# Differential keys projected already transposed, in groups of four tiles, and kept as fp32 in two row halves

**Profiler page.** How to read it: one execution, slowest core, us unless ns; L and a number is a source line. 1 busy time by engine, 2 the same in 40 slices (tenths; PEclk the granted TensorE clock), 3 DMA queues, 4 the chain that set the end, 5 groups by cost and what they waited for, 6 DMA issues and landing times.

```text
span 532.7 us, 8427 instructions; the slowest of 8 cores (526.4 to 532.7 us)
## 1 busy us (share of the span) xinstructions
PE 512.7 (96%) x2523; PEld 418.6 (79%) x2523; DVE 310.9 (58%) x501; ACT 267.4 (50%) x489; POOL 82.8 (16%) x113
## 2 busy tenths in 40 slices
PE   5999899999999999999799989999999999999995
PEld 4887787877878888886687878888888888888884
DVE  2687766743743433364877776756466574467514
ACT  4768426573452222224677756756827447056511
POOL 1024433422321221100022332100000000000001
PEclk8899899999999999999999999999999999999998
DMA  7979425343211111201100087729666566755602
GB/s 207 309 194 314 130 68 196 94 154 123 83 47 46 44 46 56 79 0 45 35 2 2 1 230 245 239 84 329 174 195 179 184 192 173 202 176 176 200 30 79
DMA packets 36613, 71.43 MB, mean 134 GB/s; under 512 B 4181, under 2 KB 7765, under 8 KB 36570
## 3 DMA queue, kind: packets, MB, share of 16 engines
q1 hardware_dynamic: 36570, 70.89, 43.3%
HBM read 69.83 MB, written 1.05 MB: 133 GB/s over the span
## 4 chain that ended last, share of the span: by engine, by line
PE 86%; DMA 4%; DVE 2%; issue 2%; ACT 2%; SPq 2%; POOL 0%; DVEq 0%; POOLq 0%; ACTq 0%
PE ps L1375 24%; PE ps L1377 24%; PE ps L1376 24%; PE ps L1507 4%; PE ps L1532 3%; DMA wkv_raw<-w_vd 2%; PE ps L1516 2%; PE ps L1420 1%; DMA xt_raw<-xt 1%; SPq L473 1%; PE ps L1505 1%; DMA ring_raw<-w_out 1%; DVE wkv_lo L995 1%; PE ps L1603 1%; PE ps L1461 1%
## 5 line engine op out<-in xcount | busy, mean ns | idle before, releaser
L1375 PE MATMUL ps<-wkv_hi,xt_hi 128*128 128x512 f32 x256 | 103.2, 403 | 2.2 <-DVE wkv_lo L995 2.2
L1377 PE MATMUL ps<-wkv_hi,xt_lo 128*128 128x512 f32 x256 | 100.3, 392 | 0.0
L1376 PE MATMUL ps<-wkv_lo,xt_hi 128*128 128x512 f32 x256 | 100.1, 391 | 0.0
L1166 DVE SCALAR_TENSOR_TENSOR ring_lo<-ring_raw,columns,ring_hi 128x512 fp32r<-128x512 f32 x96 | 66.0, 748 | 15.2 <-ACT ring_hi L793 15.2
L1375 PE MATMUL ps<-ring_hi,h_hi 128*128 128x512 f32 x176 | 69.0, 392 | 0.0
L1377 PE MATMUL ps<-ring_hi,h_lo 128*128 128x512 f32 x176 | 68.6, 390 | 0.0
L1376 PE MATMUL ps<-ring_lo,h_hi 128*128 128x512 f32 x176 | 68.5, 389 | 0.0
L793 ACT ACTIVATE ring_hi<-ring_raw,columns 128x512 fp32r<-128x512 f32 x96 | 61.9, 720 | 9.6 <-DMA ring_raw<-w_gu 9.6
L1057 DVE TENSOR_TENSOR keys<-ps,keys 64x512 fp32r<-64x512 f32 x32 | 22.1, 690 | 72.6 <-ACT keys L714 72.4
L1375 PEld LDWEIGHTS ps<-wkv_hi,xt_hi 128*128 128x128 f32 x256 | 48.2, 188 | 14.7 <-issue 5.4
L1377 PEld LDWEIGHTS ps<-wkv_hi,xt_lo 128*128 128x128 f32 x256 | 48.2, 188 | 10.6
(11 more groups left out here) (165 smaller groups left out, 872.5 us busy)
## 6 DMA issues: line engine op xcount, KB each, us to landing
ring_raw<-w_gu SPq DMA_DIRECT2D x88, 256.0 KB, 3.2
ring_raw<-w_down SPq DMA_DIRECT2D x44, 256.0 KB, 3.6
xn_sb<-xn SPq DMA_DIRECT2D x17, 512.0 KB, 4.7
xt_raw<-xt SPq DMA_DIRECT2D x14, 512.0 KB, 3.5
ring_raw<-w_out SPq DMA_DIRECT2D x12, 256.0 KB, 7.4
own_raw<-w_dq SPq DMA_DIRECT2D x8, 256.0 KB, 8.1
own_raw<-w_qa SPq DMA_DIRECT2D x8, 256.0 KB, 9.0
wkv_raw<-w_kd SPq DMA_DIRECT2D x8, 256.0 KB, 5.4
```

What stands on the lines that cost most here:

```text
L1166: dve.scalar_tensor_tensor(lo, raw, gain, hi.bitcast(F32), ALU.mult, ALU.subtract).then_inc(tail_split, 1)
L1375: pe.matmul(to, a_hi, b_hi, start=first, stop=False)
L1376: pe.matmul(to, a_hi, b_lo, start=False, stop=False)
L1377: return pe.matmul(to, a_lo, b_hi, start=False, stop=last)
```

**Timings so far.**

| what | value |
|---|---|
| time, median of 3 runs (lowest to highest) | 533.39 us (532.87 to 534.12) |
| the profiled execution: span of its slowest core, core 0 | 532.7 us |
| spans of the 8 cores | 526.4 to 532.7 us |
| TensorE matmul busy, share of the span | 512.7 us, 96% |
| VectorE, ScalarE, GpSimd busy | 310.9, 267.4, 82.8 us |
| share of the chain of waits on TensorE | 86% |
| bytes moved, mean rate | 71.43 MB, 134 GB/s |
| mean granted TensorE clock of core 0 | 0.987 |

**Computes.**

```python
h = rms_norm(x, norm_mix_pre[l])
proj = h @ w_in[l]
qa, ka, va, qd, kd, vd = jnp.split(proj, IN_SPLITS, axis=-1)
...
out_a = swa_sink_attention(qa, ka, va, swa_sinks[l])
qd = apply_rope(qd.reshape(b, s, 2 * DIFF_HEADS, HEAD_DIM), cos, sin)
kd = apply_rope(kd.reshape(b, s, 2 * DIFF_HEADS, HEAD_DIM), cos, sin)
vd = vd.reshape(b, s, DIFF_HEADS, DIFF_V_DIM)
...
out_b = diff_attention(qd, kd, vd, lam, subln_g, lambda_init)
mixed = jnp.concatenate([out_a, out_b], axis=-1) @ w_out[l]
x = x + rms_norm(mixed, norm_mix_post[l])
h = rms_norm(x, norm_ffn_pre[l])
f = (jax.nn.silu(h @ w_gate[l]) * (h @ w_up[l])) @ w_down[l]
x = x + rms_norm(f, norm_ffn_post[l])
```

**Patch.** The keys of the differential part are projected with the weights as the stationary operand, so that they come out with dimensions on partitions and 512 tokens (a group of four tiles) in the free dimension: four banks per group, each of 128 dimensions, with the weight's columns reordered on the host so that a bank holds the same half of four maps. The rotary turn is then four VectorE products per pair of banks against a table of cosines and sines with tokens in the free dimension, which is first multiplied by the tokens' RMS factors; these factors go to DRAM and come back as a row spread over all partitions. GpSimd adds, and ScalarE stores the results as fp32 into rows 0 to 63 or 64 to 127. A score unit is two fp32 matmuls over 64 rows each, one in the lower and one in the upper half of the array, into two banks; the masks of both banks come before them. The queries are kept once in each row half. The keys' transposes, `hi_k`, `lo_k` and the second split are gone. The keys of the first group are projected first of all, then the sliding-window keys and values, then the queries. The memory map and the PSUM banks are rearranged, and the DMA scratch area is smaller. The diff, cut to its core:

```diff
-    keys = sb("keys", [P, TILES, MAPS, P], 66 * KB, F32R)
-    values = sb("values", [P, TILES, DW], 130 * KB)
-    qs = sb("qs", [P, 2, 2, MAPS, P], 162 * KB, F32R)
...
+    keys = sb("keys", [P, TILES // 4, DH, 4 * P], 66 * KB)
+    values = sb("values", [P, TILES, DW], 98 * KB)
+    qs = sb("qs", [P, 2, MAPS, P], 130 * KB)
...
+    xt_hi = sb("xt_hi", [P, KC, GT], 138 * KB, F32R)
+    xt_lo = sb("xt_lo", [P, KC, GT], 154 * KB, F32R)
+    xt_raw = sb("xt_raw", [P, KC, GT], 154 * KB)
+    turns = sb("turns", [P, 2, 4, GT], 170 * KB)
+    rope_k = sb("rope_k_sb", [P, 2, GT], 186 * KB)
+    rstd_row = sb("rstd_row", [P, GT], 190 * KB)
...
+    def key_rows(r, e):
+        return HD * (e ^ r % 2)
...
+            load_kvw(0)
             sp.dma_start(columns[:, :], columns_in).then_inc(gains_loaded, 16)
...
+            load_x(0, 0)
+            for c in range(1, KC):
+                load_kvw(c)
+                load_x(0, c)
+            for c in range(KC):
+                sp.dma_start(kva_raw[:, c, :], w_kva_in[c]).then_inc(kva_loaded[c], 16)
+            sp.dma_start(halo_raw[:, :, :], halo_in.rearrange("p (c n) -> p c n", c=KC)).then_inc(halo_loaded, 16)
+            load_xn(0)
+            load_xn(1)
+            sp.dma_start(rope[:, :, :], rope_in.rearrange("j p n -> p j n")).then_inc(rope_loaded, 16)
+            sp.dma_start(rope_q[:, :, :], rope_q_in.rearrange("s p n -> p s n")).then_inc(rope_q_loaded, 16)
+            for u in range(KC):
                 load_own(u)
+                if u == 2:
+                    load_xn(2)
             for u in range(KC, OWN_UNITS):
                 load_own(u)
...
+            for c in range(KC // 2):
+                load_kvw(KC + c)
+            load_xn(3)
+            load_xn(4)
+            for c in range(KC // 2, KC):
+                load_kvw(KC + c)
...
+            write_row(0)
+            load_x(1, 0)
+            load_x(1, 1)
+            load_row(0)
+            load_xn(5)
...
+            def write_row(g):
+                sp.wait_ge(rstd_ready, rows_through(g))
+                sp.dma_start(rstd_line[g].rearrange("(p j) -> p j", p=P), rstd[:, PER_GROUP * g:PER_GROUP * (g + 1)])\
+                    .then_inc(line_written, 16)
+            def load_row(g):
+                sp.wait_ge(line_written, 16 * (g + 1))
+                if g >= 1:
+                    sp.wait_ge(rope_k_made, 2 * g)
+                sp.dma_start(rstd_row[:, :], rstd_line[g:g + 1, :].broadcast_to([P, GT])).then_inc(row_loaded, 16)
...
+            def k_sums(g):
+                for p in range(2):
+                    pool.wait_ge(k_parted, 2 * g + p + 1)
+                    pool.tensor_tensor(turns[:, p, 0, :], turns[:, p, 0, :], turns[:, p, 1, :], ALU.subtract)\
+                        .then_inc(k_summed, 1)
+                    pool.tensor_tensor(turns[:, p, 2, :], turns[:, p, 2, :], turns[:, p, 3, :], ALU.add)\
...
-            def hi_k(i):
-                j = job_of(i)
-                act.wait_ge(rope_turned, j + 1)
-                src = ps[:, turn_bank(j), :].rearrange("p (j n) -> p j n", n=P)
-                for e in range(2):
-                    last = act.activation(keys[0:HD, POS[i], e::2, :], src[e * HD:(e + 1) * HD], ACT.Copy)
-                last.then_inc(turned_hi, 1)
...
+            def store_keys(g, p):
+                for z in range(2):
+                    act.wait_ge(k_summed, 4 * g + 2 * p + z + 1)
+                    for r in range(4):
+                        src = turns[QUARTER * r:QUARTER * (r + 1), p, 2 * z, :].rearrange("p (a n) -> p a n", a=2)
+                        row = key_rows(g // 2, r % 2) + QUARTER * z
+                        last = act.activation(keys[row:row + QUARTER, g // 2::2, 2 * p + r // 2,
+                                                   (g % 2) * 2 * P:(g % 2 + 1) * 2 * P], src, ACT.Copy)
+                    last.then_inc(k_stored, 1)
...
+            def rope_table_of(g):
+                dve.wait_ge(rope_k_loaded, 16 * (g + 1))
+                dve.wait_ge(row_loaded, 16 * (g + 1))
+                for a in range(2):
+                    table = rope_k[:, a, :].rearrange("p (j n) -> p j n", n=P)
+                    dve.tensor_tensor(table, table, rstd_row[:, :].rearrange("p (n j) -> p j n", n=P), ALU.mult)\
+                        .then_inc(rope_k_made, 1)
+            def part_keys(g, p):
+                dve.wait_ge(k_projected, 2 * g + p + 1)
+                dve.wait_ge(rope_k_made, 2 * g + 2)
+                if g == 0:
+                    dve.wait_ge(own_projected, JOBS)
                 else:
-                    dve.tensor_copy(swa_kt[:, j - 4, :], ps[:, turn_bank(j), 0:P]).then_inc(turned_read, 1)
-            def lo_k(i):
-                j = job_of(i)
-                dve.wait_ge(turned_hi, 2 + i + 1)
-                src = ps[:, turn_bank(j), :].rearrange("p (j n) -> p j n", n=P)
-                for e in range(2):
-                    last = dve.tensor_tensor(keys[HD:P, POS[i], e::2, :], src[e * HD:(e + 1) * HD],
-                                             keys[0:HD, POS[i], e::2, :].bitcast(F32), ALU.subtract)
-                last.then_inc(turned_read, 1)
+                    dve.wait_ge(k_stored, 4 * (g - 1) + 2 * p + 2)
+                low, high, cos, sin = ps[:, 2 * p, :], ps[:, 2 * p + 1, :], rope_k[:, 0, :], rope_k[:, 1, :]
+                dve.tensor_tensor(turns[:, p, 0, :], low, cos, ALU.mult)
+                dve.tensor_tensor(turns[:, p, 1, :], high, sin, ALU.mult)
+                dve.tensor_tensor(turns[:, p, 2, :], high, cos, ALU.mult)
+                dve.tensor_tensor(turns[:, p, 3, :], low, sin, ALU.mult).then_inc(k_parted, 1)
...
+            def first_keys(c):
+                blocks = [slice(b * P, (b + 1) * P) for b in range(BLOCKS_K)]
+                pe.wait_ge(kvw_hi_done, c + 1)
+                pe.wait_ge(xt_hi_done, c + 1)
+                for b in range(BLOCKS_K):
+                    pe.matmul(ps[:, b, :], wkv_hi[:, 0, c, blocks[b]], xt_hi[:, c, :], start=(c == 0), stop=False)
+                pe.wait_ge(kvw_split, c + 1)
+                for b in range(BLOCKS_K):
+                    pe.matmul(ps[:, b, :], wkv_lo[:, 0, c, blocks[b]], xt_hi[:, c, :], start=False, stop=False)
+                pe.wait_ge(xt_split, c + 1)
+                for b in range(BLOCKS_K):
+                    last = pe.matmul(ps[:, b, :], wkv_hi[:, 0, c, blocks[b]], xt_lo[:, c, :], start=False, stop=(c == KC - 1))
+                    if c == KC - 1 and b % 2 == 1:
+                        last.then_inc(k_projected, 1)
+            def project_keys(g, first, end):
+                for c in range(first, end):
+                    pe.wait_ge(xt_split, KC * g + c + 1)
+                    for b in range(BLOCKS_K):
+                        if c == 0 and b % 2 == 0:
+                            pe.wait_ge(k_parted, 2 * (g - 1) + b // 2 + 1)
+                            if g >= 2:
+                                pe.wait_ge(swa_read, 2 * GROUP * (g - 2) + GROUP)
+                        of = slice(b * P, (b + 1) * P)
+                        last = product(ps[:, b, :], wkv_hi[:, 0, c, of], wkv_lo[:, 0, c, of], xt_hi[:, c, :], xt_lo[:, c, :],
+                                       c == 0, c == KC - 1)
+                        if c == KC - 1 and b % 2 == 1:
+                            last.then_inc(k_projected, 1)
...
             def score(k, unit, m, half_):
                 s, head = slot_of(k), k // 2
                 b = score_bank(unit)
+                masked = s == 0 or half_ == 1
                 if unit >= 3:
                     pe.wait_ge(exped, unit - 2)
+                if masked:
+                    for n in range(2):
+                        pe.matmul(ps[:, b + n, :], mask_rows[:, 2 * s + n, :], mask_keys[:, :], start=True, stop=False)
                 for n in range(2):
-                    pos = HALF * half_ + 4 * n
-                    masked = s == 0 or half_ == 1
-                    if masked:
-                        pe.matmul(ps[:, b + n, :], mask_rows[:, 2 * s + n, :], mask_keys[:, :], start=True, stop=False)
-                    for a in range(2):
-                        last = pe.matmul(ps[:, b + n, :].rearrange("p (a n) -> p a n", n=P), qs[:, s, a, 2 * head + m, :],
-                                         keys[:, pos:pos + 4, 2 * head + m, :], start=(a == 0 and not masked), stop=(a == 1))
+                    row = key_rows(n, m)
+                    last = pe.matmul(ps[:, b + n, :], qs[row:row + HD, s, 2 * head + m, :],
+                                     keys[row:row + HD, 2 * half_ + n, head, :], start=not masked, stop=True)
                 last.then_inc(scored, 1)
...
+            for c in range(KC):
+                first_keys(c)
+            for n in range(3):
+                own_kva(n)
+            for u in range(OWN_UNITS):
                 own(u)
...
+            middle = KC // 2
+            for g in range(GROUPS - 1):
+                if g == 1:
```

(277 more changed lines are left out.)

678 lines of the change are left out of this document (224 added, 454 removed).

**After the run.** The kernel now needs 6.0% more time.

The changed kernel took 566.33 us (median of 6, 564.40 to 568.03) against 533.39 us before: the ratio is 1.060, interval 1.056 to 1.065, so 33 us slower.

What follows compares the result with a forecast made beforehand. TensorE was taken to bound the kernel nearly everywhere; -7 (transposes) + 4 (scores) - 4 (start) - 3 (seam) = -10 to -11 us, with 1 us back for key-path waits, gave 523 us, 80% range 514 to 532.

Steps and rivals of the forecast that it cites:

- the last term of the sum: In the new key path: waits there were to give 1 us back against the gains.
- The keys' transposes: On TensorE's chain: 16 tiles of four transposes at 0.44 us a tile go, saving 7.0 us.
- The scores as fp32 pairs: 24 score units, 0.91 us each before: 0.93 to 1.4 us as one pair, adding 0 to 11 us, likeliest 4.
- The seam between last keys and first scores: From 230 to 260 us, 3.6 us idle: last keys ready a values projection earlier, gaining 2 to 3 us.
- The start: First 70 us: earlier first product (512 KB, not 768 KB) and steadier demand gain 3 to 5 us, clock loss included.

Runs made afterwards that it cites:

- run 230: Not a run label: by 70 us core 0 of the changed kernel "has run 230 projection products of 512 columns", against 182 in the kernel before.

**Why the prediction was wrong.**

Forecast were 523 us and faster; measured were 566 us against 533 before.

**The step that failed** is the last term of the sum, "1 us back for waits in the new key path". Core 0 took 554.1 us with that path and 520.2 us where its row was not fetched and its queues were reordered, so the path costs some 34 us on this core: 28.4 us of waiting, and the rest at the lowered clock behind the pauses, where a product took 0.43 us instead of 0.23.

**The main cause** of the outcome is the per-group chain that brings the tokens' RMS factors into a row over all partitions (squares on ScalarE, a write to DRAM and a read back), together with in-order queues in which other work stands behind it. With the keys before, a factor was a column beside its tokens and was applied by the same VectorE operation that turned the keys. In the changed kernel the chain took 22 us from the squares to the table in the third group, began only when the group before was done, and VectorE, in program order, held behind the table a 0.61 us copy that freed the bank of TensorE's next product. TensorE of a core at the usual clock stood 14.3 us for that copy alone, and 28.4 us in seven pauses in all; 2.0 us of these, for ScalarE's eviction of the values, are not explained by the row, as this pause stayed (3.1 to 4.4 us) where no row was fetched. With the row taken from an input and the queues reordered (a kernel that scales the keys by a fixed vector and leaves their true factors out), the time was 524.9 and 526.0 us, and its cores took 516 to 524 us, against 551 to 556 us for the cores of the changed kernel at the usual clock. That is the number for the main cause. With three queues reordered alone, everything being computed, the kernel took as long as the kernel before (ratio 1.000, 0.998 to 1.002): about 20 us of a core's loss was order, and some 10 us is the row of the first two groups, which that reordering does not move.

**What was overlooked.** The prediction read what the change takes off TensorE, and did not ask what stands ahead of what in each in-order queue. The diff shows it: in group 2 the copy is called behind the table of the same group, the table waits for the row, the squares for the row are called behind the evictions of the values, and SyncE issues the next group's loads behind the row's write and read. Only the row's own transfers (1.4 to 4.8 us and 6.3 to 8.7 us) have no counterpart in the trace of the kernel before.

**A second cause was not in the forecast at all.** With 20 warm-up transposes before the first products, at least one pair of cores had a mean granted clock of about 0.93 in each of the 6 executions; in the profiled one it fell to 0.81 at about 12 us and stayed there for some 150 us. With one transpose instead, the changed kernel took 557.5 us instead of 566.3, and no core fell: about 9 of the 33 us. Over all kernels run after the change, pairs fell in 20 of 32 executions with 20 transposes and in none of 14 with one. The strong alternative, that the long dense stretch alone brings the fall, does not fit, since the stretch is the same in both. What in the chip makes a pair fall stays open.

**What was right, and what was right by luck.** The keys' transposes, 7.0 us, are off the path. The scores as fp32 pairs were put at 0 to 11 us more, likeliest 4; they are 1.06 us a unit instead of 0.91, 3.6 us in all. The seam between last keys and first scores was to gain 2 to 3 us. In the kernel with the row from an input and the queues reordered core 0 idles 1.45 us from 230 to 260 us, against 3.6 us before, 2.1 us less. The start was put at 3 to 5 us with its clock loss and gained more. Dense products begin at 7.4 us instead of 11.1, and the idle 2.3 us before 70 us are gone. By 70 us core 0 of the changed kernel has run 230 projection products of 512 columns, and core 0 of the kernel before 182. At 0.23 us each that is 11 us of work, less 2.1 us for 19 transposes that now come later: an estimate of 9 us. For the kernel with the row from an input and the queues reordered, the prediction's sum without the failed term is 522 us, near its 525 us. That is partly luck: by the same count its start gained about 10 us (235 products by 70 us) where 4 were forecast, and 3.1 us of a pause that nobody forecast, and the clock behind it, took part of it back.
